# First recurrence tile's preparation moved into the low-rank stage, and the values' projection in groups of 512 columns

## The edit

The preparation of tile 0 is called out of the pipeline: its key sums between the products of the third block, its logarithms and exponentials on ScalarE between the sigmoids of the third and the fourth block, its products after the last `raised`. The pipeline starts one step later. Loads for tile 0 are issued after stores 11 and 15 instead of 15 and 19, those for tile 1 after stores 25, 28 and 31. Two buffers are laid out elsewhere. In the second layer the values get four weight buffers at once (two more lie over the buffers of raw weights), raw weights of the last two tiles go to other buffers, and each value matmul takes 512 columns (256 in the first bank only); stores hold 256 tokens of all heads instead of 512 tokens of four heads. The diff, cut:

```diff
@@ -500,12 +500,12 @@
             sp.wait_ge(s_sig, 2 * n + 2)
             sp.dma_start(proj_rows[4:6, :, j, cols(b)].rearrange("q p t -> p q t"),
                          out[n % 4][:]).then_inc(s_out[n % 4], 16)
-            if n == 2 * KT - 1:
+            if n == KT + 3:
                 sp.wait_ge(s_h_lo, NB * KT)
                 for i in range(4):
                     sp.wait_ge(s_out[i], 16 * (KT // 4))
-            if n in (2 * KT - 1, 2 * KT + 3):
-                ahead(n - (2 * KT - 1))
+            if n in (KT + 3, KT + 7, NB * KT - 7, NB * KT - 4, NB * KT - 1):
+                ahead(n)
         for i in range(4):
             sp.wait_ge(s_out[i], 16 * (NB * KT // 4))
 
@@ -570,6 +570,9 @@
             pe.wait_ge(s_lo, 2 * (b + 1))
             for j in range(KT):
                 n = b * KT + j
+                if b == NB - 2 and j == 3:
+                    pe.wait_ge(s_lo, 2 * (NB - 1))
+                    first_sums()
                 if n >= 3:
                     pe.wait_ge(s_sig, 2 * (n - 2))
@@ -590,10 +593,10 @@
             down(b)
             raised(b - 1)
         pe.wait_ge(s_lo, 2 * NB)
-        between()
+        first_spread()
         raised(NB - 1)
 
-    def scalar(act, between):
+    def scalar(act, between, prepared):
         def low(b):
             act.wait_ge(s_down, b + 1)
@@ -636,6 +639,7 @@
             if b == NB - 1:
                 between()
             sigmoids(b - 1)
+        prepared()
         sigmoids(NB - 1)
 
     spare += [(s_neg, 1), (s_line, len(DILATIONS)), (s_flat, len(DILATIONS)), (s_back, 2)]
@@ -744,10 +748,11 @@
         pe1 = sb("pe1", [128, KT, NCH, CHUNK + 1])
         dec = [sb(f"dec{i}", [128, KT, NCH]) for i in range(2)]
         sq, am, bt, rk = (sb(n, tile) for n in ("sq", "am", "bt", "rk"))
-        v_in = [sb(f"v{i}", tile) for i in range(2)]
+        ar = [sb("ar0", [128, KT, NCH, 128])]
         kt, bv = sb("kt", tile), sb("bv", tile)
         yv = [sb(f"yv{i}", tile) for i in range(2)]
-        ar = [sb(f"ar{i}", [128, KT, NCH, 128]) for i in range(2)]
+        v_in = [sb(f"v{i}", tile) for i in range(2)]
+        ar.append(sb("ar1", [128, KT, NCH, 128]))
         compact = [128, 2, KT, CHUNK]
         mat_b, mat_k = ([sb(f"{n}{i}", [128, 2, KT, 128]) for i in range(2)] for n in ("mat_b", "mat_k"))
         lt_hi, lt_lo, lt_less, x16, y16, w16 = (sb(n, compact, F16) for n in ("lt_hi", "lt_lo", "lt_less", "x16", "y16",
@@ -875,7 +883,17 @@
                         ahead()
 
                 def first_loads(n):
-                    if n == 0:
+                    if n > 2 * KT:
+                        after = n - 3 * KT
+                        if after == 1:
+                            load(1, "sw", 4, ["scan"])
+                            load(1, "k", 1, ["kp"])
+                        elif after == 4:
+                            load(1, "kkr", 6, ["at", "bt"])
+                        else:
+                            load(1, "a", 5, ["am", "ap"])
+                            load(1, "r", 0, ["rt", "rk"])
+                    elif n == KT + 3:
                         load(0, "kkr", 6, [])
                         sp.dma_start(cst[:], consts).then_inc(s_const, 16)
                         load(0, "sw", 4, [])
@@ -889,6 +907,7 @@
                             load(0, name, q, [])
 
                 low_sync(sp, first_loads)
+                sp.dma_start(v_in[0][:], p_view[2, :, :, tokens(0)]).then_inc(s_in_v[0], 16)
                 run(sp, step)
 
@@ -933,6 +952,7 @@
                             f.need("bonus")
                         n.did(pool.tensor_tensor(rk[:], r_in[:], am[:], ALU.mult), "rk")
 
+                step(first_tile(pool), None, None)
                 run(pool, step)
 
             dense_gpsimd(pool, recurrence)
...
+                    n.prev("rt")
+                    n.did(act.activation(pe1[:, :, :, 1:CHUNK + 1], flat, ACT.Exp, scale=-DECAY), "pe1")
+
+                def growths(n):
+                    n.did(act.activation(csum[:], csum[:], ACT.Exp, scale=DECAY), "pinv")
+
+                def chunk_decays(n, b):
+                    n.need("pe1")
+                    if b:
+                        b.need("m_sb")
+                    n.did(act.copy(dec[n.t % 2][:], pe1[:, :, :, CHUNK]), "dec")
+
+                def prepared():
+                    act.preload_act_table_set("natural_log_exp_and_others")
+                    act.wait_ge(s_const, 64)
+                    act.wait_ge(s_init, INITS)
+                    n = first_tile(act)
+                    key_norms(n)
+                    decays(n)
+                    growths(n)
+                    chunk_decays(n, None)
+
                 def step(n, f, b):
                     if f:
@@ -1043,10 +1086,11 @@
                     if n:
                         high_part(n, f, 1)
 
-                low_scalar(act, lambda: key_squares(0))
+                low_scalar(act, lambda: key_squares(0), prepared)
                 act.preload_act_table_set("natural_log_exp_and_others")
-                act.wait_ge(s_const, 64)
-                act.wait_ge(s_init, INITS)
+                high_part(first_tile(act), None, 0)
+                key_squares(1)
+                high_part(first_tile(act), None, 1)
                 run(act, step)
 
             dense_scalar(act, recurrence)
@@ -1124,15 +1168,15 @@
                     n.did(dve.scalar_tensor_tensor(am[:], am[:], 1.0, k_in[:], ALU.add, ALU.mult), "kp")
 
                 def step(n, f, b):
-                    if n and not f:
-                        for i in range(4):
-                            decay_sums(n, i)
-                        key_gains(n, f)
                     if n:
                         n.need("ksum")
                         if f:
                             masked(f, 1)
                         n.did(dve.tensor_scalar(kss[:], PS[0:64, 6, 0:128], 1e-24, None, ALU.max), "kmax")
+                    if n and not f:
+                        for i in range(4):
+                            decay_sums(n, i)
+                        key_gains(n, f)
                     if f:
                         if not n:
                             masked(f, 1)
@@ -1508,7 +1553,28 @@
                     pe.wait_ge(s_const, 64)
                     key_sums(0)
 
-                low_tensor(pe, first_sums)
+                def first_spread():
+                    n = first_tile(pe)
+                    n.need("kinv")
+                    n.did(spread(sel_t, kinv, 6), "kspread")
+
+                def first_products():
+                    n = first_tile(pe)
+                    n.need("at")
+                    n.need("rt")
+                    n.need("bt")
+                    a_products(n, 0)
+                    pe.wait_ge(s_low_sig, 2 * (T // 512) * KT - 4)
+                    a_products(n, 1)
+                    n.need("kt")
+                    n.need("a_sb", 2)
+                    a_products(n, 2)
+                    n.need("a_sb", 4)
+                    a_products(n, 3)
+                    key_sums(1)
+
+                low_tensor(pe, first_sums, first_spread)
+                first_products()
                 pe.wait_ge(s_low_sig, 2 * (T // 512) * KT)
                 pe.wait_ge(s_init, INITS)
                 run(pe, step)
@@ -1528,6 +1594,8 @@
         return scope.enter_context(nc.sbuf_tensor(f"dm_{n}", shape, dt))
 
     RING = 3
+    with ExitStack() as four:
+        v_lo = sb(four, "v_lo", [128, RING + 1, KT, 128], F32R)
     w_lo = sb(c, "w_lo", [128, RING, KT, 128], F32R)
     w1 = sb(c, "w1", [128, KT, 128])
     vec, gain, eps = sb(c, "vec", [128, 4, CB]), sb(c, "gain", [128, 2]), sb(c, "eps", [128, 1])
...
-    sb(c, "space", [128, low])
+    space = sb(c, "space", [128, low])
+    with ExitStack() as four:
+        v_hi = sb(four, "v_hi", [128, RING + 1, KT, 128], F32R)
     w_hi = sb(c, "w_hi", [128, RING, KT, 128], F32R)
-    w = [sb(c, "w0", [128, KT, 128]), w1]
+    w = [sb(c, "w0", [128, KT, 128])[:], w1[:]]
+    w += [a[:, 0:D].rearrange("p (k c) -> p k c", c=128) for a in (space, root[0])]
@@ -1587,7 +1659,7 @@
     src_v, res_v, dst_v = (a.rearrange("(j p) t -> p j t", p=128) for a in (src, residual, dst))
     rows = {n: qk[n].rearrange("(j p) t -> j p t", p=128) for n in range(2)}
     rows[2] = z_gate.rearrange("(j p) t -> j p t", p=128)
-    v_tiles = v_rows.rearrange("(b q p) e -> b p q e", q=4, p=128)
+    v_tiles = v_rows.rearrange("(b q p) e -> b p q e", q=2, p=128)
     ORDER, SECTION = (2, 0, 1, 3), (4, 5, 7, 6)
     BANK_OF = (2, 3, 4, 5, 0, 1)
 
@@ -1626,7 +1698,17 @@
 
         if N < TILES - 2:
             return N % RING
-        return 2 if N == TILES - 2 else 1
+        return RING if N == TILES - 2 else 2
+
+    def raw(N):
+
+        return w[N - TILES + 4 if N >= TILES - 2 else N % 2]
+
+    def high_of(N):
+        return (v_hi if N >= TILES - 4 else w_hi)[:, slot(N)]
+
+    def low_of(N):
+        return (v_lo if N >= TILES - 4 else w_lo)[:, slot(N)]
 
```

(99 more changed lines are left out.)

## What the kernel has to compute

```python
# layer 1
r, k, v, g = projections of the shifted, normed input      # 1024 x 1024 each
w_raw = w0 + tanh(x_w @ W_w) @ w_up;  log_decay = -exp(-softplus(-w_raw) - 0.5)
a = sigmoid(a0 + (x_a @ W_a) @ a_up)
kk = k * k_k / max(norm_per_head(k * k_k), 1e-12);  k = k * (1 + (a - 1) * k_a)
for t in tokens:        # state S per head, 64 x 64
    sa = S @ (-kk[t])
    S = S * w[t] + outer(sa, kk[t] * a[t]) + outer(v[t], k[t]);  y[t] = S @ r[t]
x = x + (group_norm(y) + bonus) * g @ w_out
# layer 2
proj = rmsnorm(x) @ w_in                                   # 1024 x 4096
u, g_b, g_c, z_conv, q, k, v, z_attn = split(proj, 8)      # 512 columns each
x = x + concat(gated_conv(u, ...), windowed_attention(q, k, v) * silu(z_attn)) @ w_out
```

## Baseline

| what | value |
|---|---|
| time, median of 3 runs | 3116.72 us (3113.39 to 3134.64) |
| span of the profiled execution | 3120.0 us, 78648 instructions |
| the profiled execution's own time | the span above, 3120.0 us, within the range of the three runs |
| TensorE busy | 2897.5 us (93%) |
| VectorE busy | 1605.3 us (51%) |
| ScalarE busy | 1080.2 us (35%) |
| GpSimd busy | 619.7 us (20%) |

### Profiler output for the unedited kernel

One profiled execution on the slowest core, in us unless ns is written; L12 is line 12 of the kernel. 1 busy time (PEld: TensorE's weight loads), 2 busy tenths in 40 slices (PEclk: granted clock), 3 DMA queues, 4 the chain that ended last, 5 costly groups with the idle time before them and its releaser, 6 DMA issues. The chain is left out here.

```text
span 3120.0 us, 78648 instructions
## 1 busy us (share of the span) xinstructions
PE 2897.5 (93%) x35058; PEld 2391.3 (77%) x35058; DVE 1605.3 (51%) x2628; ACT 1080.2 (35%) x2001; POOL 619.7 (20%) x417
## 2 busy tenths in 40 slices
PE   7999999999878888888889999999999999999899
PEld 4887888887467787777777778888777897777677
DVE  5533242433177677677764662222377204777762
ACT  4223332322635445454453441000222113556310
POOL 5522222210023232232321120000000001332320
PEclk9999999999979899899998999999999999999999
DMA  5123331211833232332316763111111226225472
GB/s 173 61 78 115 108 105 48 95 48 53 260 103 112 64 105 77 92 106 70 105 37 179 223 180 74 34 41 41 41 61 61 88 89 229 74 88 181 154 245 85
DMA packets 344272, 326.20 MB, mean 105 GB/s; under 512 B 14159, under 2 KB 258255, under 8 KB 343296
## 3 DMA queue, kind: packets, MB, share of 16 engines
q1 hardware_dynamic: 315344, 261.72, 27.6%
q10 hardware_dynamic: 24480, 47.21, 4.3%
q0 software_dynamic: 4112, 12.25, 1.5%
HBM read 203.18 MB, written 122.64 MB: 104 GB/s over the span
## 5 line engine op out<-in xcount | busy, mean ns | idle before, releaser
L331 PE MATMUL pj_ps<-pj_x_hi,pj_w_hi 128*128 128x512 f32 x1024 | 402.1, 393 | 10.6 <-DVE pj_w_lo L280 5.8
L331 PE MATMUL pj_ps<-pj_x_hi,pj_w_lo 128*128 128x512 f32 x1024 | 399.6, 390 | 0.0
L331 PE MATMUL pj_ps<-pj_x_lo,pj_w_hi 128*128 128x512 f32 x1024 | 399.5, 390 | 0.0
L1924 PE MATMUL dm_ps<-h_hi,dm_w_hi 128*128 128x512 f32 x896 | 279.5, 393 | 0.0
L1924 PE MATMUL dm_ps<-h_lo,dm_w_hi 128*128 128x512 f32 x896 | 275.9, 389 | 0.0
L1924 PE MATMUL dm_ps<-h_hi,dm_w_lo 128*128 128x512 f32 x896 | 275.8, 389 | 0.0
L221 POOL TENSOR_TENSOR pj_x<-h 128x512 f32<-128x512 f32 x128 | 166.7, 1303 | 485.5 <-DVE pj_x_lo L275 436.2
L275 DVE TENSOR_TENSOR pj_x_lo<-pj_x,pj_x_hi 128x512 fp32r<-128x512 f32 x128 | 91.4, 714 | 319.3 <-ACT pj_x_hi L350 319.1
L331 PEld LDWEIGHTS pj_ps<-pj_x_hi,pj_w_hi 128*128 128x128 f32 x1024 | 192.9, 188 | 54.6 <-DVE pj_w_lo L280 8.4
L331 PEld LDWEIGHTS pj_ps<-pj_x_lo,pj_w_hi 128*128 128x128 f32 x1024 | 193.1, 189 | 40.9 <-issue 1.0
L331 PEld LDWEIGHTS pj_ps<-pj_x_hi,pj_w_lo 128*128 128x128 f32 x1024 | 192.8, 188 | 40.4
(11 more groups left out here) (260 smaller groups left out, 6053.9 us busy)
## 6 DMA issues: line engine op xcount, KB each, us to landing
proj<-pj_out ACTq DMA_DIRECT2D x128, 256.0 KB, 2.5
pj_w<-w_in SPq DMA_DIRECT2D x32, 512.0 KB, 4.2
proj<-lr_out SPq DMA_DIRECT2D x32, 512.0 KB, 5.0
dm_w<-w_out SPq DMA_DIRECT2D x32, 512.0 KB, 5.3
dm_w<-w_in SPq DMA_DIRECT2D x32, 512.0 KB, 4.9
partial<-wa_ob SPq DMA_DIRECT2D x48, 264.0 KB, 2.2
mo_part<-partial SPq DMA_DIRECT2D x16, 792.0 KB, 8.6
wa_vt<-v_rows SPq DMA_DIRECT2D x44, 260.0 KB, 3.2
```

The source lines that it names most:

```text
L331: mm = pe.matmul(ps[i][:], wp, xp, start=k == 0 and m == 0, stop=k == KT - 1 and m == len(parts) - 1)
L1924: last = pe.matmul(PS[:, 2 * i + b, :], wp, hp[:, k, t0:t0 + 512], start=k == 0 and m == 0, stop=k == KT - 1 and m == len(parts) - 1)
```

## Measured

Run time stayed within half a per cent, down by 0.49%.

The changed kernel takes 3107.43 us (median of 20 runs, 3098.33 to 3118.18), the kernel before 3120.86 us in as many runs beside it. The ratio is 0.9951, 95% interval [0.9939, 0.9963], so it is faster by about 15 us (12 to 19). Forecast were 23 us. The profiled execution spans 3101.6 us against 3120.0.

A forecast was written before the change was run, and what follows sets the result against it. The prediction took TensorE to bound most of the kernel, but something else at the two places where the change acts. From 3116.7 us it took 13 for the head and 10 for the values: 3093.5 us, range 3084 to 3104.

The forecast's parts named there:

- 10 us from the values: Values' projection: 94 us of work and about 3.4 us of stall become 87 us with 512 columns, without the stall.
- a stall of 3.4 us: Values' matmuls, 2498.4 to 2595.8 us: 6.8 us idle booked over matmul and weight queues together, about 3.4 us real.
- so about 6 us are left and 15 go: Last sigmoids to first product of the solve: of 21.4 us, 15 go, as tile 0's 9.4 us chain begins earlier.
- 13 us for the head: Head of the recurrence, low-rank stage's last sigmoids to the solve: gain taken after the costs set against the 15 us.
- ScalarE's work: Before its last sigmoids, ScalarE gets about 4 us of exponentials and at least one more table load.
- the late key sums: VectorE needs tile 1's key sums before the first mask, and their load goes out late; no size of its own.
- the loads of tile 1 take it back: Head: tile 0's earlier loads use DMA slack from 800 to 820 us; tile 1's 2.5 MB take it back, 7 us.
- Nothing after either place waits for a fixed time, so both gains carry: After the head and the values: gains of 13 and 10 us both carry to the kernel's end.
- the feared other side: SyncE waits for tile 0's products, last stores and sigmoids fall behind; head gains nothing, later stages lose a little, 3120 us.

## Looking back

### Why the prediction was right in one half and wrong in the other

The main cause of the measured gain is the values' projection: in matmuls of 512 columns, with buffers of their own for the last weights, it takes 10 us less. With that half of the change alone the kernel took 0.9960 of the time before (12 us less), with the half at the head of the recurrence alone 1.0011, with both 0.9951 (15 us less). The prediction asked for 10 us from the values and 13 from the head.

**Values: right.** The prediction took 226 ns for a matmul of 512 columns against 122 for one of 256, and a stall of 3.4 us that ends because the last two weight tiles get buffers of their own. From the first value matmul to the first of the attention 103.4 us became 93.4, in the whole change and with the values alone. The Trainium skill, "TensorE: Matmul & The Clock Gate", section "Back-to-back issue gap", gives N/2.4 + 2.5 ns for an isolated matmul at the high clock, which is 109 ns for 256 columns and 216 for 512. The traces lie 10 to 13 ns above it, and this decides: by the formula two matmuls of 256 columns cost 2 ns more than one of 512, in the traces 18 ns more. The same section of the Trainium skill gives about 131 ns for a matmul of 512 columns in a sustained stream of weight loads and matmuls; the stream here took 226 ns. Why the narrow ones cost more was not tried; the weight loads were busy 31.92 of 32 us with them and 49.69 of 60 with the wide ones, so the weight loads are the likely limit of the narrow ones.

**The step that failed: from "so about 6 us are left and 15 go" to "13 us for the head", that is, 2 us for everything that works against it.** The first part held: between the last sigmoid of the low-rank stage and the first product of tile 0's solve lay 21.4 us before and 4.9 us in the change. But the sum left the last sigmoid where it was. The loads of tile 1, ScalarE's work and the late key sums, all named, were priced at 2 us together, and the last sigmoid alone ended 11.1 us later (times in the stage are counted from ScalarE's first tanh of the second token block, since the stage itself began later in the changed kernel). So the solve gained 5.5 us, not 13, and the preparation of tile 1 (VectorE's product of r and the decays) 6.6 us.

Putting the sigmoids right would not have been enough. The operands of tile 0's solve were ready 11.8 us sooner (81.0 us after that tanh against 92.8), but the key squares of tile 1 on ScalarE came only 3.1 us sooner, and the solve stood behind the key sums made from them. The load of these keys was issued 8.5 us sooner in the stage and took 9.4 us to land in place of 4.1. In the change ScalarE reached the key squares just as the load landed. With the loads of tile 1 put after the last store, the sigmoids ended 5.6 us sooner, but the load was issued later and ScalarE waited 5.6 us for it; with the key sums of tile 1 also put behind the first products of the solve, the solve began 7.3 us sooner than in the change and tile 1's product only 0.8 us sooner, 0.9 us of the difference being one product of TensorE at half the clock. In the change and in these orders of loads and key sums the key squares began at 83.4 to 83.9 us. An order in which the keys of tile 1 are loaded ahead of the last stores, with nothing else of tile 1 among them, was not tried, so that no order gives more is not shown.

**The DMA queues: named, but under-priced.** The prediction wrote that "the loads of tile 1 take it back", 7 us, and let the earlier loads of tile 0 pay for them. What the runs show of the 11.1 us: with tile 1's loads after the last store, 5.6 us go away; 5.5 us stay, with ScalarE's break for tile 0 and the earlier loads of tile 0. The prediction counted ScalarE's work between the sigmoids as time of ScalarE, but not what it does to the stores. For 5.3 us ScalarE makes no sigmoids, so there is nothing to store, and the DMA engines that are the limit run at a share of 0.34 from 848 to 854 us, against 1.02 with the preparation put behind the sigmoids. With that, the last sigmoid ended 8.4 us sooner, but this also kept the load of tile 1's keys out of the stores, so the break's own part lies below. The two table loads in the break took 1.28 us each; the Trainium skill, "ScalarE: Activation LUTs", section "What ACT_TABLE_LOAD costs", gives 1283 ns for one, and the trace agrees. The same section of the Trainium skill adds some 1380 ns of drain for each, of which the trace shows nothing: the next activation starts 1.30 us after the first load's start.

**"Nothing after either place waits for a fixed time, so both gains carry": right for the values, not shown for the head.** The profiled span shrank by 18.4 us: 10.1 between the values' first matmul and the attention, 6.6 in the head, 2.7 in the recurrence, 1.5 and 0.8 in the stages around the values; and 3.3 were lost before that first tanh. Behind this loss stand two falls of TensorE's granted clock, at 266 us and near 760 us, in the changed kernel and not before. So 3.3 of the head's 6.6 us were left at tile 1 in the span. In time even these did not show: with the head alone a gain over 3 us is excluded. Two things cover it. The recurrence took 703 to 722 us for the same instructions in the eight profiles. And with the head alone the mean granted clock was lower, 0.9688 against 0.9711, worth some 5 us by an estimate from the runs of the kernel before, in which 0.001 less clock went with 2.0 us more; in its profile the start of the attention ran at half the clock and took 7.3 us longer. Whether the lower clock comes with the new head or by chance stays open, and with it whether the 6.6 us are lost or hidden.

The measured time, 3107.4 us, lies above the range (3084 to 3104). By the ratio, 8 us of the forecast gain are missing, most of them the head's. The other 6 us to the forecast 3093.5 are not the change's: the time before was 3120.86 us in 20 runs, not the 3116.7 that the forecast started from (4 us), and the ratio of the two medians is a little above 0.9951 (2 us).

Of the feared other side, that SyncE waits for tile 0 before it issues the loads of tile 1 and the last stores and sigmoids fall behind in full queues, the first half did not occur in the change (tile 0's product was done at 859.2, the load was due at 863.4) and the second did, by the 11.1 us above. With the preparation put behind the sigmoids the wait came too: 12 us of idle DMA engines, and tile 1's product at 113.7 us against 110.1 before.

### What to carry to other kernels

When the first item of a pipeline is prepared earlier, price the second one too: the start is worth only what its slowest load gains, and here a load issued 8.5 us earlier into a full queue landed 3.1 us earlier. Where a producer's stores keep the DMA engines full, a pause for other work has a price, even if the producer has slack itself; it can still pay, as it did here, where the solve came 8.1 us later without it. And a product split in two passes over the same rows cost its narrower matmuls and a wait for the weights between the passes; both showed in the row of one line and were gained in full.

### What the runs showed of the hardware

The granted clock of TensorE fell after one idle gap and held after another of nearly the same length, with the same work around it. Before, 1.81 us idle ended at 266.45 us; in the changed kernel 1.89 us idle ended at 266.39. The windows behind them, before and then changed:

```profile
266.00:270.00 4.00, 3.54 (x15) 2.93 (x16) 2.42 (x4) 1.19 (x2) 0.94 (x1) 1.00 0.45 144
...
762.00:766.00 4.00, 4.00 (x19) 3.25 (x18) 0.03 (x1) 2.89 (x6) 0.00 (x0) 1.00 0.00 0
```

```profile
266.00:270.00 4.00, 3.61 (x11) 2.91 (x12) 2.35 (x4) 1.10 (x2) 1.01 (x1) 0.72 0.44 137
...
762.00:766.00 4.00, 4.00 (x11) 3.13 (x10) 2.13 (x4) 4.00 (x9) 0.00 (x0) 0.50 0.01 4
```

0.50 is the lower level, 1.2 GHz. Near 760 us the gap was 3.25 us in both. From 266 to 274 us 27 matmuls started against 34, about 1.6 us of work; the projections' last matmuls start at 753.8 and 756.0. The fall came in all six profiles with the new head and in neither of the two with the old one, though the change edits nothing that runs up to there. Why was not found, so a piece of the head's gain may be taken by it in the times as well.

The start of the attention ran at a clock of 0.50 for some 20 us in two of the eight profiles (with the head's half of the change alone, and in the change with tile 1's loads after the last store and its key sums behind the first products of the solve). Its first 48 products took 26 us there against 19 in the other six.

Full DMA engines moved fewer bytes with loads of tile 1, in rows of 512 bytes, than with stores in rows of 2 KB. In the changed kernel stores alone (838 to 848 us) made 371 GB/s at a share of 1.04. With tile 1's loads all behind the last store, these alone (866 to 874) made 287 GB/s at 1.04. Among the stores it was uneven: 190 GB/s at 0.89 from 854 to 863 us, with two of the loads, and 339 at 1.08 from 863 to 871, with one. That the rows are the reason was not tried.
